# Matmuls without effect on TensorE at the block seams of a three-block transformer kernel

**Profiler page.** One profiled execution on the slowest core, in us unless ns is written; L12 is line 12 of the kernel. 1 busy time (PEld: TensorE's weight loads), 2 busy tenths in 40 slices (PEclk: granted clock), 3 DMA queues, 4 the chain that ended last, 5 costly groups with the idle time before them and its releaser, 6 DMA issues. The chain is left out here.

```text
span 3235.4 us, 48335 instructions
## 1 busy us (share of the span) xinstructions
PE 2963.0 (92%) x19343; PEld 2609.6 (81%) x19343; DVE 2137.1 (66%) x3333; ACT 1575.3 (49%) x2500; POOL 96.1 (3%) x132
## 2 busy tenths in 40 slices
PE   7998998799999998978989799989998679999997
PEld 6897876578999997847978599768987679999997
DVE  5456498666666666376664666756555758888887
ACT  3453413344444444254443544544345358778875
POOL 0000000000000000200000000000000100000000
PEclk9998999999999999989999899989999779999999
DMA  6443478865565654404434244424552048899885
GB/s 264 160 158 145 178 318 341 332 227 212 207 213 211 211 184 175 158 1 156 182 144 156 79 182 162 152 85 156 178 193 105 1 185 336 334 335 326 329 338 199
DMA packets 76684, 647.57 MB, mean 200 GB/s; under 512 B 6088, under 2 KB 31176, under 8 KB 34016
## 3 DMA queue, kind: packets, MB, share of 16 engines
q1 hardware_dynamic: 49440, 620.05, 51.3%
q10 hardware_dynamic: 27072, 25.17, 2.4%
HBM read 631.56 MB, written 13.63 MB: 199 GB/s over the span
## 5 line engine op out<-in xcount | busy, mean ns | idle before, releaser
L346 DVE TENSOR_TENSOR weight_lo<-ring,weight_hi 128x1024 fp32r<-128x1024 f32 x236 | 289.6, 1238 | 263.9 <-ACT weight_hi L339 256.2
L1172 PE MATMUL ps<-x_hi,up_hi 128*128 128x256 f32 x1632 | 460.8, 282 | 3.4 <-DVE up_lo L1261 3.2
L1176 PE MATMUL ps<-x_hi,up_lo 128*128 128x256 f32 x1632 | 459.8, 282 | 0.0
L1175 PE MATMUL ps<-x_lo,up_hi 128*128 128x256 f32 x1632 | 459.7, 282 | 0.0
L339 ACT ACTIVATE weight_hi<-ring 128x1024 fp32r<-128x1024 f32 x236 | 245.2, 1053 | 185.3 <-PE ps L516 117.5
L1266 DVE TENSOR_TENSOR down_lo<-ring,down_hi 128x1024 fp32r<-128x1024 f32 x182 | 222.8, 1224 | 166.2 <-ACT down_hi L1225 166.2
L1172 PEld LDWEIGHTS ps<-x_hi,up_hi 128*128 128x128 f32 x1632 | 311.3, 191 | 11.4 <-DVE up_lo L1261 4.0
L1175 PEld LDWEIGHTS ps<-x_lo,up_hi 128*128 128x128 f32 x1632 | 311.2, 191 | 6.8
L1176 PEld LDWEIGHTS ps<-x_hi,up_lo 128*128 128x128 f32 x1632 | 311.1, 191 | 0.0
L1225 ACT ACTIVATE down_hi<-ring 128x1024 fp32r<-128x1024 f32 x182 | 193.2, 1062 | 232.5 <-PE ps L1197 232.5
L494 PE MATMUL ps<-x_hi,weight_hi 128*128 128x256 f32 x1024 | 293.1, 286 | 8.3 <-DVE weight_lo L346 7.7
(11 more groups left out here) (540 smaller groups left out, 6359.2 us busy)
## 6 DMA issues: line engine op xcount, KB each, us to landing
ring<-in_stream SPq DMA_DIRECT2D x181, 2048.0 KB, 7.8
ring<-in_experts SPq DMA_DIRECT2D x121, 1536.0 KB, 8.5
ring<-in_stream SPq DMA_DIRECT2D x22, 1536.0 KB, 6.4
gates<-kept_gates ACTq DMA_DIRECT2D x12, 1024.0 KB, 8.8
kept_gates<-away_first ACTq DMA_DIRECT2D x8, 768.0 KB, 10.9
kept_gates<-away_last ACTq DMA_DIRECT2D x8, 768.0 KB, 10.4
params_mix<-in_mix SPq DMA_DIRECT2D x1, 3072.0 KB, 21.5
params_ln<-in_ln SPq DMA_DIRECT2D x2, 1024.0 KB, 5.1
```

The source lines that it names most:

```text
L346: dve.tensor_tensor(self.place(self.lo, b), self.raw(b), self.place(self.hi, b), ALU.subtract).then_inc(self.split, 1)
L1172: last = pe.matmul(out, hi[:, o:o + P], x_hi[:, k, :], start=(k == 0), stop=False)
L1175: pe.matmul(out, hi[:, o:o + P], x_lo[:, k, :], start=False, stop=False)
L1176: last = pe.matmul(out, lo[:, o:o + P], x_hi[:, k, :], start=False, stop=(k == DK - 1))
```

**Old kernel.**

| what | value |
|---|---|
| median of three runs | 3230.02 us (3227.59 to 3230.28) |
| profiled execution, span | 3235.4 us |
| TensorE busy | 2963.0 us (92%), 19343 matmuls |
| VectorE, ScalarE busy | 2137.1 us (66%), 1575.3 us (49%) |
| mean granted clock of TensorE | 0.952 |
| waits before the transposes of line 538, nine places | 77.1 us (38.7 + 13.1 + 10.0 + 8.0 + 7.3) |

**Reference program.**

```python
def first_block(x, ...):
    z = x @ w_in[i] + b_in[i]
    u_a, v_a, q_b, k_b, v_b, g_a, g_b = jnp.split(z, splits, axis=-1)
    a = gmlp_spatial_gating(gelu(u_a), gelu(v_a), ...)
    o = moba_attention(q_b, k_b, v_b, rel_bias)
    m = sigmoid(g_a) * (a @ w_proj_a[i]) + sigmoid(g_b) * (o @ w_proj_b[i])
    h = layer_norm(alpha * x + m @ w_out[i], ln1_g[i], ln1_b[i])
    f = peer_ffn(h, ...)                      # 16384 experts of one row each, 128 chosen per token
    e = (p[i] @ ple_w_proj[i]) * sigmoid(h @ ple_w_gate[i] + ple_b_gate[i])
    x = layer_norm(alpha * h + f + e, ln2_g[i], ln2_b[i])

def second_block(x, ...):                     # i = 0: nsa_mixer, i = 1: fox_mixer
    for i in range(DEPTH_2):
        x = x + rms_norm(mixer(rms_norm(x, norm_g[i, 0]), ...), norm_g[i, 1])
        x = x + rms_norm(squared_relu_mlp(rms_norm(x, norm_g[i, 2]), ...), norm_g[i, 3])

def third_block(x, c, ...):                   # layer 0: mlstm, swiglu; layer 1: hgrn2, moe
    for layer in range(DEPTH_3):
        shift1, scale1, gate1, shift2, scale2, gate2 = split(silu(c) @ ada_w[layer] + ada_b[layer], 6)
        x = x + gate1 * mixer(rmsnorm(x, norm1_w[layer]) * (1 + scale1) + shift1, ...)
        x = x + gate2 * ffn(rmsnorm(x, norm2_w[layer]) * (1 + scale2) + shift2, ...)
    return rmsnorm(x, final_norm_w)
```

**Patch.** A helper `keep_warm(pe, n, bank)` issues `n` matmuls of a constant tile of ones, read as bf16: 128 rows by 512 columns, into a PSUM bank that nothing uses there. It signals nothing and waits for nothing. It is called from 19 lines, with 3 to 40 matmuls each, at the start or the end of TensorE's program of a block, or ahead of a wait in it. In one place (the output product with the first layer norm) a new wait on the reading of the product stands ahead of it, and `n_read` gets one more increment for that; in `spread_gates` a wait until the last early tile is read is added; in `HeadNorm.turn` the order of two waits is swapped. In post norms without a mixer or other work, a TensorE program is added.

```diff
@@ -529,6 +529,12 @@
 
+        def keep_warm(pe, n, bank):
+
+            columns = ones[:].bitcast(BF16)
+            for _ in range(n):
+                pe.matmul(ps[:, bank, :], columns[:, 0:P], columns, start=True, stop=True, skip_group_check=True)
+
         def transposes(pe, src, ready, freed, blocks=DK, banks=4, first=0):
...
@@ -649,6 +655,7 @@
 
+                keep_warm(pe, 11, 0)
                 pe.wait_ge(self.scaled, TT)
...
@@ -804,6 +811,7 @@
                         last.then_inc(mixed, 1)
+                    keep_warm(pe, 11, 4)
 
...
@@ -858,6 +866,7 @@
                 def _(pe):
+                    keep_warm(pe, 8, 3)
                     at = 0
...
@@ -867,6 +876,7 @@
                         at = parts_t(pe, weights, rhs, at, t_ready, t_read, u_ready if at == 0 else None)
+                    keep_warm(pe, 9, 4)
 
...
@@ -927,8 +937,11 @@
                 def _(pe):
+                    keep_warm(pe, 8, 0)
                     for at in range(2):
                         parts_n(pe, weights, x_parts, at, n_ready, n_read)
+                    pe.wait_ge(n_read, 1)
+                    keep_warm(pe, 28, 4)
                     pe.wait_ge(normed, TT)
...
@@ -946,6 +959,8 @@
                                                   ALU.add, ALU.mult).then_inc(mean_ready, 1)
+                            elif t == TT - 1:
+                                last.then_inc(n_read, 1)
                     dve.wait_ge(params_loaded, 16)
...
@@ -1204,6 +1219,8 @@
                         norm.turn(pe)
+                    else:
+                        keep_warm(pe, 8, 3)
                     up(0)
...
@@ -1587,6 +1605,10 @@
 
+                @block.tensor
+                def _(pe):
+                    keep_warm(pe, 40, 0)
+
                 @block.vector
...
@@ -1716,6 +1738,7 @@
                     row = first_row
+                    keep_warm(pe, 23, 5)
                     for s in range(steps):
...
@@ -1747,6 +1770,8 @@
                             stream.pending = True
+                    pe.wait_ge(early_read, EARLY - first_early)
+                    keep_warm(pe, 18, 5)
 
...
@@ -1815,6 +1840,7 @@
                 def _(pe):
+                    keep_warm(pe, 10, 0)
                     for j in range(EARLY):
...
@@ -1862,14 +1888,19 @@
                     def _(pe):
+                        keep_warm(pe, 14, 0)
                         mixer.turn(pe)
...
                             parts_n(pe, weights, mixer.parts, at, n_ready, n_read, mixer.ready)
-
-                if beside is not None:
+                        keep_warm(pe, 24, 0)
+
+                else:
                     @block.tensor
                     def _(pe):
-                        beside.select(pe)
+                        if beside is not None:
+                            beside.select(pe)
+                        else:
+                            keep_warm(pe, 27, 0)
 
...
@@ -2450,9 +2481,11 @@
                     def _(pe):
+                        keep_warm(pe, 22, 0)
                         mixer.turn(pe)
...
                             parts_n(pe, weights, mixer.parts, at, n_ready, n_read, mixer.ready)
+                        keep_warm(pe, 14, 0)
 
...
@@ -2628,9 +2661,10 @@
                 for b in range(DK):
-                    pe.wait_ge(self.normed, b + 1)
                     if b >= 4:
                         pe.wait_ge(self.ready, b - 3)
+                        keep_warm(pe, 3, b % 4)
+                    pe.wait_ge(self.normed, b + 1)
                     for t in range(TT):
...
@@ -3279,6 +3313,7 @@
                             last.then_inc(nat_ready, 1)
+                    keep_warm(pe, 4, 7)
                     pe.wait_ge(assigned_ready, 1)
...
```

**Effect.** Run time went down by 0.53%.

The kernel after takes 3212.92 us in the median (3205.88 to 3216.94, six runs) against 3228.94 us before (3222.06 to 3233.48, six runs): a ratio of 0.9947, 95% interval 0.9937 to 0.9957, or 17 us less by the ratio (0.0053 x 3228.94). The interval lies clear of 1: the kernel is faster by half a percent, within the forecast range.

A forecast was written before the change was run, and what follows sets the result against it. Where the change acts, a chain of norms was taken to bound the kernel, with TensorE waiting. Seams 18 us plus mixture 4 us less overruns 2 us gave 20 us, so 3210 us, between 3188 and 3224 us.

The forecast's parts named there:

- The main cause: In TensorE's waits the clock falls to 0.50; added matmuls should leave it at 1.00 when real work begins.
- The step of 1 us at each of some 18 seams: About 18 seams at 1 us, 18 us: 0.5 us stays from transposes, 1 to 1.5 us where split products follow.
- The term of 4 us for the mixture: At the mixture's start, router matmuls, transposes and gathers gain 6 us, less what small matmuls lose by not holding the clock.
- The 2 us for added matmuls that overrun their waits: Where added matmuls run past the awaited signal, about 2 us are lost.
- The slower outcome: Added matmuls at 0.46 us overrun waits in most of 19 lines by 0.5 to 1 us: about 3240 us, chance 0.05.

**Why the prediction was right in its total and wrong in where it came from.**

**The main cause was right.** The prediction said that TensorE's clock falls in the waits at block seams, and that matmuls without effect keep it at its full level for the work behind. With every added matmul cut from 512 to 8 columns and all else kept, the kernel took 3228.59 us against 3229.51 us before (ratio 1.000, interval 0.999 to 1.0009): no gain is left. So the 17 us that the change brings (3212.92 us against 3228.94 us, ratio 0.9947, interval 0.9937 to 0.9957) come from the granted clock, not from the added waits or programs.

**The total was right, in part by luck.** 20 us were forecast (18 us at the seams, 4 us in the mixture, 2 us lost again), 17 us were measured. The total holds because seams that gave nothing and a mixture that gave 0.6 us were made up for by a few places that gave far more than their 1 us.

**The step of 1 us at each of some 18 seams was wrong in kind.** It spread the gain evenly. The eight seams ahead of a pre-norm's 16 transposes gave nothing that could be measured: with only the calls at those seams the ratio was 0.9996 (0.9987 to 1.0005), without them the kernel kept 0.9953 (0.9939 to 0.9966). At the seam at 1267 us the next weight tile's product starts 7.30 us after the first transpose at clock 1.00, and 7.28 us at 0.50. ScalarE's copies of the transposed blocks set the pace there: they take 4.46 us from the first start to the last end in the trace after, and took 4.47 us before. The prediction saw ScalarE busy without a break and still left 0.5 us or more per seam; the two traces show that nothing stays at this one. The gain lies where a product follows the wait directly with its operands ready: the four mixers' output products give 1.8 to 2.4 us each, 8.8 us together by the start times of VectorE's instructions against the run with 8 columns. At one of those products three steps take 2.16 us where they took 3.99 us. By the same comparison a further 5.6 us come from the stretch with the spreading of the expert gates and the early experts. The first block's attention, output product and norm give 4.3 us by it and 8.6 us against the profiled execution of before: where no matmuls of 512 columns were added, the clock at the attention's start was at 0.50 from 148 to 156 us in one execution and at 0.98 to 1.00 in the other. Against these stand 4.0 us lost in other stretches. Of them 1.69 us stand at one place, in the search of the experts: VectorE comes earlier, but waits 2.66 us there for ScalarE where it waited 0.98 us. Which call in the first block earned how much was not tried.

**The term of 4 us for the mixture was mis-sized: it was 0.6 us** (28.28 us before and 27.64 us after from the first transpose to the first expert product). The prediction allowed that the router's small matmuls may not hold the clock. What happened came earlier: the clock fell in a wait of 4.15 us in the middle of the transposes, and the router matmuls took 7.00 us and the transposes 3.65 us, exactly as before. With that wait and the router filled as well, the stretch shrank from 27.64 to 23.93 us. The time was there; the change does not reach it.

**The 2 us for added matmuls that overrun their waits** do not show as such. In the trace after the added matmuls stand in 29 places; in 23 of them TensorE is idle again behind the last one, for 0.07 to 1.61 us, so what it waited for came only after them. In the chain of transposes ahead of the output product at 2550 us none delayed the work: from the seventh transpose to the last pair's start it is 5.92 us after (2551.79 to 2557.71) and was 5.90 us before (2572.78 to 2578.68). One does show, at the mixture's start, where four of them stand between the transposes and the rank matmuls, which start 4.76 us after the first of these transposes instead of 3.45 us. The slower outcome, which rested on overruns of 0.5 to 1 us in most places with nothing given back, did not come.

The Trainium skill, in "TensorE: Matmul & The Clock Gate", Part 1, names two states of that clock, 1.2 and 2.4 GHz; the trace agrees: at an output product three matmuls of 512 columns take 1.28 us from start to next start at a granted clock of 0.50 (2580.45 to 2581.73 in the trace before) and 0.68 us at 1.00 (2559.37 to 2560.05 in the trace after). The same part of that page of the Trainium skill puts the penalty of the ramp to the higher state below 1% of a typical kernel's span; here, where the clock falls again and again at seams, what the change won back is 0.43 to 0.63%.

**What to carry to other kernels.**

Ask at each wait not only how long it is but what TensorE does right behind it. Where a product with ready operands followed, filling the wait returned 1.8 to 2.4 us here; where ScalarE first had to pass on every block, it returned nothing that could be measured. Fill the last wait ahead of that product, and look for a second wait between the filler and the work: at the mixture's start the clock that the first filling had held up fell again in one of 4.15 us. The mean granted clock is no measure of what is won: 0.965 stood beside 3212.65 us and beside 3228.74 us.

**What the runs showed that was not expected.**

- The two halves of the change, the calls at the pre-norm seams alone and all calls but these, have the same mean granted clock, 0.965 (before: 0.952 to 0.957), and ratios of 0.9996 and 0.9953. Only one of them shortened the kernel.
- With the change, the mixture's 32 router matmuls of 8 columns in a row, 7.00 us of TensorE nearly without a gap, ran at a granted clock of 0.50 to their end after the wait of 4.15 us in which the clock fell. At 1.00, four of them take 0.51 us from first start to last end.
- 465 added matmuls are 108.5 us of TensorE's busy time, and all but a few stand in waits: the one delay that shows is 1.3 us, at the mixture's start (4.76 against 3.45 us).
